# Multiples of 64 bytes for the large tiles, and attention scores, maxima and exponentials signalled by halves

## The chip, the cores and the metric

One core of one Trainium2 chip runs the whole program. TensorE (PE) multiplies, VectorE (DVE), ScalarE (ACT) and GpSimd (POOL) work on tiles in SBUF, which has 128 partitions, and SyncE (SP) issues most transfers. The metric is the device time of one execution in microseconds, as the median of several runs. All times below are in us, unless ns is said.

## What is computed

512 tokens of 1024 features in float32 go through two layers and a second block. A layer is a modulated SwiGLU, a token mix (a gated MLP over tokens, differential attention, and a sparse attention with compressed, selected and window keys) and a second SwiGLU. The second block has a convolution module, a stick-breaking attention and 512 gathered experts.

```python
def _swiglu(h, w_gate, w_up, w_down):
    return (jax.nn.silu(h @ w_gate) * (h @ w_up)) @ w_down

def _masked_softmax(s, mask):
    p = jax.nn.softmax(jnp.where(mask, s, jnp.finfo(jnp.float32).min), axis=-1)
    return jnp.where(mask, p, 0.0)

# in _diff_attention, for each block of 128 queries
    s = jnp.einsum('bhmqd,bhmkd->bhmqk', qi, k).astype(jnp.float32) * scale
    p = _masked_softmax(s, t[:, None] >= pos[None, :])
    a = p[:, :, 0] - lam * p[:, :, 1]
    return jnp.einsum('bhqk,bhkd->bhqd', a.astype(v.dtype), v)
```

## The kernel before

**Stages.** `first_block` (L2168) runs `first_modulation` and then a hardware loop over the two layers: `ffn` 0, `proj`, `rope_gate_cmp`, `soft_attention`, `out_proj` "1", `ffn` 1. The second block is `proj2`, `convs`, `stick_attention`, `out_proj` "2"; then `peer` computes keys and reads 512 experts by gathers of 1 MB, and a matmul at L2126 sums them (its moving tiles are `g_ring` and `xT`). Each stage is a block in which every engine runs its own program, held together by semaphores.

**Products.** The float32 weights come as rows of 128x1024 into `wraw` (two slots), ACT rounds them to `whi` (L251), POOL puts the rest in `wlo` (L255), with four slots each. Activations are split likewise into a high and a low tile of 128 x 8 x 512 (`f_hh`/`f_hl`, `p_hh`/`p_hl`, `o_yh`/`o_yl`; L409 and L412, or L389 and L398), all in the rounded 4-byte format fp32r. `Stream.products` (L258) then makes three matmuls for each 128x128 of weights, high by high (L262), high by low (L263) and low by high (L264), where the 128x512 activations are the moving operand. `ffn` does so for 22 pairs of gate and up columns (`f_ps`, 8 slices of 128 each) and for 8 output columns of the second product over 22 slices (`f_psD`, which reads `f_ah`/`f_al` and a part that was kept, `f_ahe`/`f_ale`). Other matmuls take plain float32 (`p_psT` at L696, with `p_wt` as the moving tile, and L2126).

**Places.** `nc.sbuf_tensor` places tiles one behind the other in a partition, each start rounded up to 32 bytes, and frees them when their stack of contexts closes. `const` starts at byte 16,512; behind it come `xT`, `q1`, `eps`, `zero`, `wraw`, `whi`, `wlo` and `rstd` (L2145 to 2154), in the first block `crow`, `par`, `mod`, `gain`, `raw`, `lam` (L2172 to 2177), and then the tiles of the stages: in `ffn` `f_ah`, `f_al`, `f_ahe`, ..., `f_hh`, `f_hl`, or `z`, `tok`, ..., `p_hh`, `p_hl`. `xT` starts at 21,888, `whi` at 47,424, `wlo` at 63,808, `par` at 86,336, `mod` at 89,440, `gain` at 89,728, `raw` at 89,824 and `lam` at 90,112. The second block's tiles start behind `rstd`, without those of the first.

**Attention.** `soft_attention` runs 48 steps g: 6 tiles (2 of the differential, 4 of the sparse attention) of 8 steps, step u of a tile with query block i = u // 2 and so with n = 128 (i + 1) keys. PE computes the scores of two halves h (two maps or two heads) into a slot of `a_psS` (L969), adds the mask (L972) and counts `a_s`; DVE takes the negated maxima of both halves in one reduction (L1120) and counts `a_nm`; ACT takes the exponentials half by half with their sums (L1073) and counts `a_e`; DVE weighs the probabilities (L1128 to 1139); PE transposes them (L984), ACT copies the transposed ones to `a_pt` (L1085), and PE multiplies them with the values. There are two slots of scores: PE waits for both exponentials of step g - 2 before it writes those of g. On ACT, step g's exponentials stand ahead of step g - 2's copies.

Of the kernel before, what the change touches and what calls it, by code (L numbers as in the profile page):

```python
# [15 lines left out]
F32 = mybir.dt.float32  # L16
# [3 lines left out]
ALU = mybir.AluOpType  # L20
ACT = mybir.ActivationFunctionType
X = mybir.AxisListType.X

P = 128
# [19 lines left out]
C_IDENT, C_ONES, C_BLK, C_MASK, C_ROTD, C_ROTN = 0, 128, 256, 384, 512, 640  # L44
C_CADD, C_CMUL, C_LAM, C_STRICT, C_BLK256, C_INVC, C_IOTA = 768, 892, 1016, 1020, 1148, 1276, 1308
C_SCALE = 1324
C_ALL = 1340

C_COSD, C_SIND, C_COSN, C_SINN = 0, 512, 1024, 1536


P_BADA, P_NG, P_LNG, P_BS, P_SUBG, P_LAMV, P_PE, P_ALL = 0, 72, 96, 352, 608, 609, 737, 769

Q_CAW, Q_CAB, Q_NG, Q_NB, Q_PSC, Q_CCW, Q_L1G, Q_L1B, Q_FG, Q_ALL = 0, 62, 64, 66, 68, 70, 76, 84, 92, 100


GU, DQ, DK, NQ, KC, VC, KS, KW, NZ = 0, 2, 4, 6, 10, 12, 14, 15, 16
# [361 lines left out]
def ffn(nc, T, layer, which):  # L419
# [11 lines left out]
    with ExitStack() as ctx:  # L431
# [12 lines left out]
        c3.enter_context(nc.sbuf_tensor("f_hold" + str(which), [P, 2 * (KF - KL), S], F32R))  # L444
        sg = sb("f_sg", [P, 2, S])
        a32 = sb("f_a32", [P, 2, S])
        lt = sb("f_lt", [P, 4])
        some = sb("m_some", [P, 4])
        with ExitStack() as c2:
            hh = c2.enter_context(nc.sbuf_tensor("f_hh" + str(which), [P, KD, S], F32R))  # L450
            hl = c2.enter_context(nc.sbuf_tensor("f_hl" + str(which), [P, KD, S], F32R))
# [8 lines left out]
        with nc.Block() as block:  # L460
# [101 lines left out]
            def _(dve):  # L562
# [13 lines left out]
                if EARLY:  # L576
                    with dve.Fori(0, EARLY) as i:
                        for g in range(2):
                            gated(i, g, ah[:, i * 2 + g], al[:, i * 2 + g])
                            dve.wait_ge(M["m_early"][g], i * 16 + 16)  # L580
                            for h in range(2):
                                mod_dot(nc, T, dve, M, erow[:, g, h], eprod[:, :], some[:, 2 * g + h:2 * g + h + 1],
                                        i * 4 + 2 * g + h)
                        dve.wait_ge(M["m_dot"], i * 4 + 5)
                        nc.vector.tensor_copy(T.raw[:, bass.ds(i * 4 + 16, 4)], some[:, :]).then_inc(M["m_raw"], 1)
                        dve.wait_ge(M["m_raw"], i + 1)
                with dve.Fori(EARLY, KL // 2) as i:
                    for g in range(2):
# [325 lines left out]
def soft_attention(nc, T):  # L914
# [15 lines left out]
    with ExitStack() as ctx:  # L930
# [2 lines left out]
        sb = lambda n, s: ctx.enter_context(nc.sbuf_tensor(n, s, F32))  # L933
        pb = sb("a_p", [P, SLOTS, 2, S])
        PT = sb("a_pt", [P, 2, 2, 2, TT, P])
        nm = sb("a_nm", [P, SLOTS, 2])
        sm = sb("a_sm", [P, SLOTS, 2])
        rc = sb("a_rc", [P, SLOTS, 2])
        cs = sb("a_cs", [P, TT, 2, 32])
        cst = sb("a_cst", [P, 3, TT, 2])  # L940
        ctp = sb("a_ctp", [64, S])
        oT = sb("a_o", [P, 2, S])
        sq = sb("a_sq", [P, 2, S])
# [10 lines left out]
        with nc.Block() as block:  # L954
            @block.tensor
            def _(pe):
                def scores(g):
                    da, t, i, s = place(g)
                    if g >= 2:
                        pe.wait_ge(M["a_e"], 2 * (g - 1))  # L960
                    n = P * (i + 1)
                    for h in range(2):
                        if da:
                            p0, d = 64 * s + 32 * h, 32
                            lhs, rhs = T.z[p0:p0 + d, DQ + t, i * P:n], T.z[p0:p0 + d, DK + t, 0:n]
                        else:
                            p0, d = 64 * h, 64
                            lhs, rhs = T.z[p0:p0 + d, NQ + t, i * P:n], T.z[p0:p0 + d, (KS, KW)[s], 0:n]
                        nc.tensor.matmul(psS[:, g % 2, h, 0:n], lhs, rhs, start=True, stop=True,  # L969
                                         tile_position=(p0, 0))  # L970
                    for h in range(2):
                        mm = nc.tensor.matmul(psS[:, g % 2, h, i * P:n], T.maskb[:, 0:P], T.maskb[:, P:2 * P],  # L972
                                              start=False, stop=True, skip_group_check=True)
                    mm.then_inc(M["a_s"], 1)

                def turn_probs(g):
                    da, t, i, s = place(g)
# [86 lines left out]
            @block.scalar  # L1064
            def _(act):
                def exps(g):
                    da, t, i, s = place(g)
                    n = P * (i + 1)
                    act.wait_ge(M["a_nm"], g + 1)
                    if g >= SLOTS:  # L1070
                        act.wait_ge(M["a_t"], turns(g - SLOTS + 1))
                    for h in range(2):
                        nc.scalar.activation(pb[:, g % SLOTS, h, 0:n], psS[:, g % 2, h, 0:n], ACT.Exp,  # L1073
                                             bias=nm[:, g % SLOTS, h:h + 1], scale=1.0,
                                             accum_out=sm[:, g % SLOTS, h:h + 1]).then_inc(M["a_e"], 1)

                def take_turned(g):
                    da, t, i, s = place(g)
                    v = g // 2
                    if v >= 2:  # L1080
                        act.wait_ge(M["a_pv"], v - 1)
                    for h in range(1 if da else 2):
                        n = turns(g) + h
                        act.wait_ge(M["a_t"], n + 1)
                        nc.scalar.activation(PT[:, v % 2, s, h, 0:i + 1, :].rearrange("p k q -> p (k q)"),  # L1085
                                             psT[:, n % 2, 0:(i + 1) * P], ACT.Copy).then_inc(M["a_te"], 1)

                for g in range(G + 2):
                    t, u = g // U - DA_TILES, g % U
                    nsa = 0 <= t < NSA_TILES  # L1090
                    if g < G:
                        exps(g)
                    if nsa and u == 4:
                        act.wait_ge(M["a_cm"], t + 1)
                        nc.scalar.activation(csv, csv, ACT.Exp).then_inc(M["a_ce"], 1)
                    if g >= 2:
                        take_turned(g - 2)
                    if u == 4 and 1 - DA_TILES <= t <= 0:
                        n = t + DA_TILES - 1
                        act.wait_ge(M["a_o"], n + 1)  # L1100
                        nc.scalar.activation(sq[:, n], oT[:, n], ACT.Square).then_inc(M["b_sq"], 1)
                    if t == 0 and u == 6:
                        act.wait_ge(M["b_sum"], 1)
                        nc.scalar.activation(root[:, :], psC[:, SUM0:SUM0 + 16], ACT.Sqrt,
                                             bias=T.eps[:, 0:1]).then_inc(M["b_root"], 1)

            @block.vector
            def _(dve):
# [7 lines left out]
                def maxima(g):  # L1116
                    da, t, i, s = place(g)
                    n = P * (i + 1)
                    dve.wait_ge(M["a_s"], g + 1)
                    nc.vector.tensor_reduce(nm[:, g % SLOTS], psS[:, g % 2, :, 0:n], X, ALU.max,  # L1120
                                            negate=True).then_inc(M["a_nm"], 1)

                def weigh(g):
                    da, t, i, s = place(g)
# [84 lines left out]
def out_proj(nc, T, at, first, tag):  # L1209

    with ExitStack() as ctx:
# [2 lines left out]
        yl = ctx.enter_context(nc.sbuf_tensor("o_yl" + tag, [P, KD, S], F32R))  # L1214
        acc = ctx.enter_context(nc.sbuf_tensor("o_acc" + tag, [P, S], F32))
        sq = ctx.enter_context(nc.sbuf_tensor("o_sq" + tag, [P, 2, S], F32))
        pre = ctx.enter_context(nc.sbuf_tensor("o_pre" + tag, [P, 1], F32))
        W = Stream(nc, T, M, at)
        ps = ctx.enter_context(nc.psum_tensor("o_ps" + tag, [P, 4, S], F32))
        psN = ctx.enter_context(nc.psum_tensor("o_psN" + tag, [P, S], F32))  # L1220
# [2 lines left out]
        with nc.Block() as block:  # L1223
# [9 lines left out]
            @block.scalar  # L1233
            def _(act):
                W.ahead(act=act)
                for k in range(KD):
                    nc.scalar.activation(yh[:, k], T.y[:, k], ACT.Copy).then_inc(M["x_hi"], 1)
                W.round(act, 0, 3)
                if first:
                    nc.scalar.activation(pre[:, :], T.eps[:, 0:1], ACT.Sqrt).then_inc(M["o_pre"], 1)  # L1240
                for o in range(KD):
                    n = o + 4
                    if n < ends:
                        W.round(act, n // 4, n % 4)
                    if first:
                        Q.square(act, o, M["o_res"])
                if first:
                    Q.root(act)
# [890 lines left out]
def build(nc, d):  # L2139
# [3 lines left out]
    with ExitStack() as ctx:  # L2143
# [1 line left out]
        T.const = sb("const", [P, C_ALL])  # L2145
        T.xT = sb("xT", [P, KD, S])
        T.q1 = sb("q1", [P, Q_ALL])
        T.eps = sb("eps", [P, 2])
        T.zero = sb("zero", [P, P])
        with ExitStack() as cw:  # L2150
            T.wraw = cw.enter_context(nc.sbuf_tensor("wraw", [P, 2, D], F32))
# [16 lines left out]
def first_block(nc, T):  # L2168

    with ExitStack() as c1:  # L2170
        s1 = lambda n, s: c1.enter_context(nc.sbuf_tensor(n, s, F32))
        T.crow = s1("crow", [P, D])  # L2172
        T.par = s1("par", [P, P_ALL])
        T.mod = s1("mod", [P, 72])
        T.gain = s1("gain", [P, 24])
        T.raw = s1("raw", [P, 72])
        T.lam = s1("lam", [P, 2])
        first_modulation(nc, T)
        with nc.Fori(0, L) as layer:
            ffn(nc, T, layer, 0)  # L2180
            with ExitStack() as c2:
                s2 = lambda n, s: c2.enter_context(nc.sbuf_tensor(n, s, F32))
                T.z = s2("z", [P, NZ, S])
                T.tok = s2("tok", [P, TT, NTOK])
                T.kcmp = s2("kcmp", [P, 64])
                T.vcmp = s2("vcmp", [64, P])
                T.maskb = c2.enter_context(nc.sbuf_tensor("maskb", [P, 2 * P], BF16))
                T.rope = s2("rope", [P, 4 * S])
                proj(nc, T, layer)
                T.y = s2("y", [P, KD, S])  # L2190
                rope_gate_cmp(nc, T, layer)
                soft_attention(nc, T)
                out_proj(nc, T, layer * LAYER_T + FFN_T + PROJ_T, True, "1")
            ffn(nc, T, layer, 1)
# [151 lines left out]
```

## Time and profile before

| | us |
|---|---|
| median of three runs | 4209.27 (4205.86 to 4209.38) |
| the profiled execution | 4210.44 |
| its span in the trace | 4208.7 |

| stage, us of the span | layer 1 | layer 2 |
|---|---|---|
| `ffn` 0 | 50 to 420 | 1223 to 1597 |
| `proj` | 433 to 503 | 1610 to 1704 |
| `soft_attention` | 623 to 782 | 1800 to 1962 |
| `out_proj` "1" | 783 to 835 | 1960 to 2011 |
| `ffn` 1 | 840 to 1207 | 2020 to 2393 |

`first_modulation` is the 50 us ahead of it all, `proj2` runs from 2406 to 2496, `out_proj` "2" from 2660 to 2700, and the experts from 2894 to the end. In the profile, an engine's busy time counts its instructions, "x" is how many, PEld is the weight load that stands ahead of each matmul, and a granted clock of 1.00 is the higher level of TensorE's clock, 0.50 the lower. TensorE is pipelined: a matmul's duration is longer than the time from its start to the next one's.

### The profile page before, as it was taken

The numbers are of one execution on the slowest core, as the hardware profiler recorded it, in microseconds if no ns is written. First come the engines' busy times: TensorE is split into PE (matmuls) and PEld (weight loads), VectorE is DVE, ScalarE is ACT, GpSimd is POOL, SyncE is SP. The second block draws the span as 40 slices with busy tenths as digits, with TensorE's granted clock in tenths as the row PEclk, the third lists the DMA queues.
The fourth block names the chain that finished last, engine by engine and source line by source line (L and its number), as shares of the span: only waits on it lengthen the run. The fifth ranks groups of instructions, "written<-read, shape, count | busy, mean of one in ns | idle before, by whom it ended". The sixth has DMA issues, their size and how long they took to land. (4 is left out here: it accounts for less than half of the span.)

```text
span 4208.7 us, 44381 instructions
## 1 busy us (share of the span) xinstructions
PE 3548.1 (84%) x13472; PEld 2349.3 (56%) x13472; DVE 2197.6 (52%) x4380; ACT 1234.4 (29%) x2245; POOL 1628.3 (39%) x1127
## 2 busy tenths in 40 slices
PE   6999988899989999888999994795777777786877
PEld 4888745588868887556788772472332333332332
DVE  5535246433336452364333326377666676666766
ACT  3332215433233322144333224322222221221221
POOL 3446310244545464201344443133443443443442
PEclk9999987999999999969999996897988988998988
DMA  5536310122435363100224320026999999999997
GB/s 225 189 117 223 121 45 1 46 90 95 169 131 184 106 241 130 60 1 31 81 96 151 115 81 0 25 85 286 422 422 377 422 422 383 419 422 422 382 422 332
DMA packets 141090, 838.88 MB, mean 199 GB/s; under 512 B 15792, under 2 KB 16432, under 8 KB 63920
## 3 DMA queue, kind: packets, MB, share of 16 engines
q0 software_dynamic: 73728, 536.90, 30.7%
q1 hardware_dynamic: 67248, 300.53, 20.0%
q8 instruction: 63, 1.03, 0.1%
q14 instruction: 51, 0.42, 0.0%
HBM read 835.27 MB, written 2.10 MB: 199 GB/s over the span
## 5 line engine op out<-in xcount | busy, mean ns | idle before, releaser
L255 POOL TENSOR_TENSOR wlo<-wraw,whi 128x1024 fp32r<-128x1024 f32 x341 | 861.6, 2531 | 1416.4 <-ACT whi L251 1416.1
L2126 PE MATMUL g_psF<-g_ring,g_diagb 128*128 128x512 f32 x1792 | 849.9, 635 | 342.0 <-ACT g_diagb L2104 342.0
L2126 PEld LDWEIGHTS g_psF<-g_ring,g_diagb 128*128 128x128 f32 x1792 | 360.0, 204 | 834.5 <-issue 426.1
L2063 DVE CUSTOM_DVE_ANT_0 g_prod<-g_ring,g_xrow 128x1024 f32<-128x1024 f32 x448 | 548.9, 1225 | 174.1 <-DMA g_ring<-in_uv,g_ix 152.4
L262 PE MATMUL f_ps<-f_hh,whi 128*128 128x512 f32 x1408 | 559.8, 398 | 47.7 <-DVE f_hl L398 47.7
L251 ACT ACTIVATE whi<-wraw 128x1024 fp32r<-128x1024 f32 x341 | 360.9, 1059 | 806.9 <-DMA wraw<-in_wts 392.6
L263 PE MATMUL f_ps<-f_hl,whi 128*128 128x512 f32 x1408 | 559.0, 397 | 0.0
L264 PE MATMUL f_ps<-f_hh,wlo 128*128 128x512 f32 x1408 | 558.6, 397 | 0.0
L2014 POOL DMA_INDIRECT g_ring<-in_uv,g_ix x448 | 465.9, 1040 | 205.4 <-POOL g_ix L2009 103.9
L570 DVE TENSOR_TENSOR f_a<-f_sg,f_ps 128x512 f32<-128x512 f32 x88 | 60.6, 689 | 533.7 <-PE f_ps L264 512.6
L262 PEld LDWEIGHTS f_ps<-f_hh,whi 128*128 128x128 f32 x1408 | 265.9, 189 | 116.1 <-issue 50.9
L264 PEld LDWEIGHTS f_ps<-f_hh,wlo 128*128 128x128 f32 x1408 | 265.7, 189 | 65.4
L263 PEld LDWEIGHTS f_ps<-f_hl,whi 128*128 128x128 f32 x1408 | 265.8, 189 | 64.8
L2099 ACT ACTIVATE g_dotb<-g_dotb 128x4 f32<-128x4 f32 x128 | 26.3, 205 | 861.9 <-DVE g_dotb L2063 861.9
L2009 POOL COPY g_ix<-idx 128x4 uint32 x128 | 45.8, 358 | 525.9 <-PE g_psF L2126 490.7
L130 DVE CUSTOM_DVE_ANT_0 m_prod<-m_wrow,crow 128x1024 f32<-128x1024 f32 x104 | 181.1, 1741 | 57.8 <-DMA m_wrow<-in_ada 47.5
L262 PE MATMUL f_psD<-f_ah,whi 128*128 128x512 f32 x512 | 202.5, 396 | 0.0
L263 PE MATMUL f_psD<-f_al,whi 128*128 128x512 f32 x512 | 202.5, 396 | 0.0
L264 PE MATMUL f_psD<-f_ah,wlo 128*128 128x512 f32 x512 | 202.5, 396 | 0.0
L2104 ACT ACTIVATE g_diagb<-const,g_wgt 128x128 f32<-128x128 f32 x512 | 163.6, 390 | 42.3 <-DVE g_wgt L2067 41.7
L628 DVE SCALAR_TENSOR_TENSOR xT<-f_psD,mod,xT 128x512 f32<-128x512 f32 x32 | 24.0, 751 | 247.9 <-PE f_psD L264 247.9
L1073 ACT ACTIVATE a_p<-a_psS,a_nm 128x128 f32<-128x128 f32 (+3 forms) x192 | 99.7, 525 | 115.1 <-DVE a_nm L1120 108.3
(362 smaller groups left out, 5418.6 us busy)
## 6 DMA issues: line engine op xcount, KB each, us to landing
wraw<-in_wts SPq DMA_DIRECT2D x344, 512.0 KB, 3.5
m_wrow<-in_ada SPq DMA_DIRECT2D x52, 1024.0 KB, 7.0
m_erow<-in_ada SPq DMA_DIRECT2D x28, 1024.0 KB, 5.2
c_w<-in_w SPq DMA_DIRECT2D x2, 4096.0 KB, 12.2
wrawe<-in_wq SPq DMA_DIRECT2D x16, 512.0 KB, 3.4
g_ring<-in_uv,g_ix POOLq DMA_INDIRECT x448, 18.6
p_wt<-in_wtok SPq DMA_DIRECT2D x2, 3168.0 KB, 12.0
xT<-in_xT SPq DMA_DIRECT2D x1, 2048.0 KB, 12.2
```

What stands on the lines that cost most here:

```text
L130: nc.vector.tensor_tensor_reduce(prod, row, T.crow[:, :], 1.0, 0.0, ALU.mult, ALU.add, out).then_inc(M["m_dot"], 1)
L251: self.nc.scalar.activation(self.T.whi[:, j % 4], self.T.wraw[:, j % 2], ACT.Copy).then_inc(self.M["w_hi"], 1)
L255: self.nc.gpsimd.tensor_tensor(self.T.wlo[:, j % 4], self.T.wraw[:, j % 2], self.T.whi[:, j % 4].bitcast(F32), ALU.subtract).then_inc(self ...
L262: self.nc.tensor.matmul(out, hi, xh, start=first, stop=False)
L263: self.nc.tensor.matmul(out, hi, xl, start=False, stop=False)
L264: return self.nc.tensor.matmul(out, lo, xh, start=False, stop=last)
L570: nc.vector.tensor_tensor(a32[:, g], sg[:, g], ps[:, 2 * g + 1], ALU.mult).then_inc(M["f_prod"], 1)
L1073: nc.scalar.activation(pb[:, g % SLOTS, h, 0:n], psS[:, g % 2, h, 0:n], ACT.Exp, bias=nm[:, g % SLOTS, h:h + 1], scale=1.0, accum_out=sm[: ...
L2014: nc.gpsimd.indirect_dma_start(slots[s * G + k], None, T.d["uv"], bass.IndirectOffsetOnAxis(ap=ix[:, s, k:k + 1], axis=0)).then_inc(M["g_u ...
L2063: nc.vector.tensor_tensor_reduce(prod[:, :], ub[s][k], xrow[:, :], 1.0, 0.0, ALU.mult, ALU.add, dot[:, s, k:k + 1]).then_inc(M["g_dot"], 1)
L2104: nc.scalar.activation(diag[:, s, k], ident, ACT.Copy, scale=wgt[:, s, k:k + 1]).then_inc(M["g_diag"], 1)
L2126: mm = nc.tensor.matmul(psF[:, c], diag[:, s, k], vb[s][k][:, c * S:(c + 1) * S], start=False, stop=False, skip_group_check=True)
```

## The change

Small tiles get longer rows, so that every large tile starts at a multiple of 64 bytes in its partition: `const`, `par`, `q1`, `eps`, `mod`, `gain`, `raw`, `lam`, `tok`, and in the stages `f_lt`, `m_some`, `a_nm`, `a_sm`, `a_rc`, `a_cst` and `o_pre`. Reads of them are cut to the part that is used. In `soft_attention` the score, maximum and exponential of a step are signalled for each half: PE waits for the exponential of its own half, and each mask matmul counts `a_s`; DVE makes two reductions, each with its own wait; ACT waits for each half's maximum.

```diff
-C_ALL = 1340
+C_ALL = 1344
-P_BADA, P_NG, P_LNG, P_BS, P_SUBG, P_LAMV, P_PE, P_ALL = 0, 72, 96, 352, 608, 609, 737, 769
+P_BADA, P_NG, P_LNG, P_BS, P_SUBG, P_LAMV, P_PE, P_ALL = 0, 72, 96, 352, 608, 609, 737, 784
-... Q_FG, Q_ALL = 0, 62, 64, 66, 68, 70, 76, 84, 92, 100
+... Q_FG, Q_ALL = 0, 62, 64, 66, 68, 70, 76, 84, 92, 112
...
-        lt = sb("f_lt", [P, 4])
-        some = sb("m_some", [P, 4])
+        lt = sb("f_lt", [P, 16])
+        some = sb("m_some", [P, 16])
...
-        nm = sb("a_nm", [P, SLOTS, 2])
-        sm = sb("a_sm", [P, SLOTS, 2])
-        rc = sb("a_rc", [P, SLOTS, 2])
+        nm = sb("a_nm", [P, SLOTS, 4])[:, :, 0:2]
+        sm = sb("a_sm", [P, SLOTS, 4])[:, :, 0:2]
+        rc = sb("a_rc", [P, SLOTS, 4])[:, :, 0:2]
...
-        cst = sb("a_cst", [P, 3, TT, 2])
+        cst = sb("a_cst", [P, 4, TT, 2])
...
                 def scores(g):
                     da, t, i, s = place(g)
-                    if g >= 2:
-                        pe.wait_ge(M["a_e"], 2 * (g - 1))
                     n = P * (i + 1)
                     for h in range(2):
+                        if g >= 2:
+                            pe.wait_ge(M["a_e"], 2 * (g - 2) + h + 1)
...
                         mm = nc.tensor.matmul(psS[:, g % 2, h, i * P:n], T.maskb[:, 0:P], T.maskb[:, P:2 * P],
                                               start=False, stop=True, skip_group_check=True)
-                    mm.then_inc(M["a_s"], 1)
+                        mm.then_inc(M["a_s"], 1)
...
                 def exps(g):
-                    act.wait_ge(M["a_nm"], g + 1)
                     if g >= SLOTS:
                         act.wait_ge(M["a_t"], turns(g - SLOTS + 1))
                     for h in range(2):
+                        act.wait_ge(M["a_nm"], 2 * g + h + 1)
...
                 def maxima(g):
-                    dve.wait_ge(M["a_s"], g + 1)
-                    nc.vector.tensor_reduce(nm[:, g % SLOTS], psS[:, g % 2, :, 0:n], X, ALU.max,
-                                            negate=True).then_inc(M["a_nm"], 1)
+                    for h in range(2):
+                        dve.wait_ge(M["a_s"], 2 * g + h + 1)
+                        nc.vector.tensor_reduce(nm[:, g % SLOTS, h:h + 1], psS[:, g % 2, h, 0:n], X, ALU.max,
+                                                negate=True).then_inc(M["a_nm"], 1)
...
-        T.eps = sb("eps", [P, 2])
+        T.eps = sb("eps", [P, 16])
...
-        T.mod = s1("mod", [P, 72])
-        T.gain = s1("gain", [P, 24])
-        T.raw = s1("raw", [P, 72])
-        T.lam = s1("lam", [P, 2])
+        T.mod = s1("mod", [P, 80])
+        T.gain = s1("gain", [P, 32])
+        T.raw = s1("raw", [P, 80])
+        T.lam = s1("lam", [P, 16])
...
-                T.tok = s2("tok", [P, TT, NTOK])
+                T.tok = s2("tok", [P, TT, NTOK + 8])
```

## Rows read from the trace of the kernel before

**Rows 1.** The page: busy us of each engine, share of the span, instructions.
```profile
PE 3548.1 (84%) x13472; PEld 2349.3 (56%) x13472; DVE 2197.6 (52%) x4380; ACT 1234.4 (29%) x2245; POOL 1628.3 (39%) x1127
```
**Rows 2.** By stretch: length, busy PE, PEld, DVE, ACT, POOL, clock, DMA share, GB/s.
```profile
850.00:1200.00 350.00, 350.00 (x1502) 281.32 (x1501) 112.98 (x108) 113.92 (x119) 170.99 (x71) 1.00 0.35 123
2420.00:2494.00 74.00, 74.00 (x328) 61.29 (x327) 10.00 (x15) 15.61 (x15) 35.28 (x15) 1.00 0.34 114
790.00:830.00 40.00, 40.00 (x173) 32.20 (x172) 5.21 (x7) 10.96 (x14) 24.24 (x13) 1.00 0.28 92
2668.00:2696.00 28.00, 28.00 (x125) 23.21 (x124) 3.85 (x6) 3.25 (x4) 9.54 (x4) 1.00 0.11 38
623.00:782.00 159.00, 134.69 (x976) 84.60 (x976) 103.89 (x284) 87.61 (x282) 0.00 (x0) 0.83 0.00 1
```
**Rows 3.** Matmuls of `p_psZ`: count, ns min/median/max, first and last start, forms.
```profile
L262 PE MATMUL p_psZ<-p_hh,whi x256: 399/399/767, 433.0 to 1702.8; 128*128 128x512 f32 x128
...
L263 PE MATMUL p_psZ<-p_hl,whi x256: 392/392/628, 433.6 to 1703.1; 128*128 128x512 f32 x128
...
L264 PE MATMUL p_psZ<-p_hh,wlo x256: 392/394/628, 434.0 to 1703.3; 128*128 128x512 f32 x128
...
L262 PE MATMUL p_psZ<-p_xh,whi x128: 389/389/764, 2406.3 to 2495.6; 128*128 128x512 f32 x128
```
**Rows 4.** By stretch, as Rows 2: the experts, and the start of `ffn` 0.
```profile
3000.00:3200.00 200.00, 150.05 (x321) 63.97 (x322) 135.47 (x306) 44.18 (x117) 89.36 (x101) 0.89 1.01 422
...
49.90:53.30 3.40, 3.40 (x8) 2.72 (x9) 3.33 (x5) 1.44 (x2) 0.00 (x0) 0.50 1.01 424
```
**Rows 5.** Groups by form: busy us, mean ns, idle before, and releaser.
```profile
L262 PE MATMUL f_ps<-f_hh,whi 128*128 128x512 f32 x1408 | 559.8, 398 | 47.7 <-DVE f_hl L398 47.7
...
L262 PE MATMUL f_psD<-f_ah,whi 128*128 128x512 f32 x512 | 202.5, 396 | 0.0
...
L262 PE MATMUL p_psZ<-p_hh,whi 128*128 128x512 f32 x256 | 104.2, 407 | 17.7 <-DVE p_hl L398 17.7
...
L262 PE MATMUL o_ps<-o_yh,whi 128*128 128x512 f32 x192 | 78.4, 408 | 12.2 <-DVE o_yl L412 12.2
...
L2126 PE MATMUL g_psF<-xT,g_diagb 128*128 128x512 f32 x256 | 115.1, 592 | 0.0
...
L696 PE MATMUL p_psT<-p_wt,p_h 128*128 128x512 f32 x128 | 56.2, 592 | 0.0
...
L1120 DVE TENSOR_REDUCE a_nm<-a_psS 128x2 f32<-128x1024 f32 x24 | 29.4, 1224 | 27.5 <-PE a_psS L972 27.4
...
L1120 DVE TENSOR_REDUCE a_nm<-a_psS 128x2 f32<-128x512 f32 x24 | 16.6, 692 | 28.0 <-PE a_psS L972 27.8
...
L1120 DVE TENSOR_REDUCE a_nm<-a_psS 128x2 f32<-128x256 f32 x24 | 10.1, 422 | 25.0 <-PE a_psS L972 25.0
```
**Rows 6.** Line 412 on DVE, columns as Rows 3.
```profile
L412 DVE TENSOR_TENSOR o_yl<-y,o_yh x24: 682/685/693, 782.8 to 2658.5; 128x512 fp32r<-128x512 f32 x24
```
**Rows 7.** Timeline of attention, layer 1: start, length, engine, line, [idle <-releaser].
```profile
743.04 1.22 DVE L1120 TENSOR_REDUCE a_nm<-a_psS 128x2 f32<-128x1024 f32 x1
...
744.17 0.16 DVE L1128 RECIPROCAL a_rc<-a_sm 128x2 f32<-128x2 f32 x1
...
745.63 0.87 ACT L1085 ACTIVATE a_pt<-a_psT 128x384 f32<-128x384 f32 x2
...
746.26 0.96 PE L984 MATMUL a_psT<-const,a_p 128*128 128x128 f32 x7 [1.43 <-ACT a_pt L1085]
```
**Rows 8.** Waits of PE, 623 to 782: us in total, times, longest.
```profile
PE a_psT L984 <- ACT a_pt L1085: 13.5, 12, 2.1
...
PE a_psS L969 <- ACT a_p L1073: 0.3, 1, 0.3
```
**Rows 9.** Maxima and exponentials, both layers: idle until this releaser, us, times.
```profile
  DVE a_nm L1120: 108.3, 74
  PE a_psS L972: 85.1, 59
```

More of the change, by code:

```diff
@@ L46 @@
 C_SCALE = 1324
-C_ALL = 1340
+C_ALL = 1344
 C_COSD, C_SIND, C_COSN, C_SINN = 0, 512, 1024, 1536
-P_BADA, P_NG, P_LNG, P_BS, P_SUBG, P_LAMV, P_PE, P_ALL = 0, 72, 96, 352, 608, 609, 737, 769
-Q_CAW, Q_CAB, Q_NG, Q_NB, Q_PSC, Q_CCW, Q_L1G, Q_L1B, Q_FG, Q_ALL = 0, 62, 64, 66, 68, 70, 76, 84, 92, 100
+P_BADA, P_NG, P_LNG, P_BS, P_SUBG, P_LAMV, P_PE, P_ALL = 0, 72, 96, 352, 608, 609, 737, 784
+Q_CAW, Q_CAB, Q_NG, Q_NB, Q_PSC, Q_CCW, Q_L1G, Q_L1B, Q_FG, Q_ALL = 0, 62, 64, 66, 68, 70, 76, 84, 92, 112
 GU, DQ, DK, NQ, KC, VC, KS, KW, NZ = 0, 2, 4, 6, 10, 12, 14, 15, 16
@@ L584, in _ @@
                         dve.wait_ge(M["m_dot"], i * 4 + 5)
-                        nc.vector.tensor_copy(T.raw[:, bass.ds(i * 4 + 16, 4)], some[:, :]).then_inc(M["m_raw"], 1)
+                        nc.vector.tensor_copy(T.raw[:, bass.ds(i * 4 + 16, 4)], some[:, 0:4]).then_inc(M["m_raw"], 1)
                         dve.wait_ge(M["m_raw"], i + 1)
@@ L1216, in out_proj @@
         sq = ctx.enter_context(nc.sbuf_tensor("o_sq" + tag, [P, 2, S], F32))
-        pre = ctx.enter_context(nc.sbuf_tensor("o_pre" + tag, [P, 1], F32))
+        pre = ctx.enter_context(nc.sbuf_tensor("o_pre" + tag, [P, 16], F32))
         W = Stream(nc, T, M, at)
@@ L1239, in _ @@
                 if first:
-                    nc.scalar.activation(pre[:, :], T.eps[:, 0:1], ACT.Sqrt).then_inc(M["o_pre"], 1)
+                    nc.scalar.activation(pre[:, 0:1], T.eps[:, 0:1], ACT.Sqrt).then_inc(M["o_pre"], 1)
                 for o in range(KD):
```

## Prediction, on record before the run

> **What bounds the kernel now.** The first view to read is the page's line of busy time: TensorE is busy for 3548 of 4209 us [rows 1]. That is an average over unlike stages, so the next view is the table by stretch [rows 2]. In a feed-forward stretch (850 to 1200 us) TensorE is busy for all 350.00 us at a granted clock of 1.00, and so it is in the output projection of layer 1 (790 to 830), in the projection of the second block (2420 to 2494) and in its output projection (2668 to 2696). DVE, ACT, POOL and the DMA engines are there busy for between a tenth and two thirds of the time: what counts in these stages is the time from one matmul's start to the next. The column to read is that of the weight loads, one for each matmul: 350.00 / 1501 = 233.2 ns, 40.00 / 172 = 232.6 ns, but 74.00 / 327 = 226.3 ns and 28.00 / 124 = 225.8 ns. All are the three matmuls 128x128 by 128x512 of lines 262 to 264, from the same weight tiles `whi` and `wlo`, and the two output projections even run the same function. The durations say the same: of the projection's three matmuls those of the first block last 399, 392 and 394 ns, those of the second block 389 ns each [rows 3].
>
> What differs is where the moving operand lies. Tiles are placed one behind the other, with starts rounded up to 32 bytes. Counting on from `const` at byte 16,512, `lam` starts at 90,112 and takes 8 bytes; `f_ah`, `z` and every tile behind them in the layer loop then start at 32 past a multiple of 64: `f_ah` 90,144, `f_hh` 188,512, `p_hh` and `o_yh1` 161,440. Those of the second block start at multiples of 64 (`p2_xh` 143,680, `o_yh2` 135,488), as `whi` and `wlo` do everywhere. I take this as the cause: a row of 2048 bytes that begins at an odd multiple of 32 costs 6 to 7 ns more as a moving operand. From 2900 us on, the experts' stage moves 422 GB/s at a DMA share of 1.01 [rows 4]; it is bound by its gathers, holds 31% of the span, and the change leaves its place and code alone.
>
> **Part 1, the padding.** After it the same count gives `f_ah` 90,368, `f_hh` 188,800, `p_hh` and `o_yh1` 161,792, all multiples of 64. The counts come from the groups of line 262, times three for lines 262 to 264 [rows 5]: 1408 of `f_ps`; for `f_psD` 22 slices of 128 x 8 outputs x 4 calls = 704, of which 512 read `f_ah` and the rest the held `f_ahe`; 256 of the first block's `p_psZ`; and of the 192 of `o_ps` the 128 of the layers: (1408 + 704 + 256 + 128) x 3 = 7488. At the start of each of these eight stages, behind a pause, TensorE runs for some 3.4 us at the granted clock 0.50, its lower level, with 8 matmuls in it, 425 ns each [rows 4]; 8 x 8 = 64, with the part at the ends some 90, are counted as gaining nothing. So 7400 matmuls, each x ns shorter. From the durations x is (10 + 3 + 5) / 3 = 6.0; from the stretches 233.2 - 226.3 = 6.9 and 232.6 - 225.8 = 6.8. I take 6.6: 7400 x 6.6 = **49 us**, between 44 and 51. By stage that is 1584 x 6.6 = 10.5 us for each of four feed-forward calls, 2.5 for each projection, 1.3 for each output projection. All of it lies on the path, since TensorE never pauses there. What is late next is the supply of weights: POOL (`wlo`) and ACT (`whi`) have four tenths of their time left or more in [rows 2], and the second block already lives at 226 ns with the same supply.
>
> The Trainium skill speaks against this: "Advanced Engine Details and Errata", section Memory Cachelines, gives SBUF lines of 16 bytes, and says that what costs is leaving a line with fewer than two hits. A contiguous row of 2048 bytes covers 128 whole lines from a start at 32 as from one at 64, and by that rule the sum of this part would be 0. The pairs of stretches in [rows 2] say 6.6 ns; I go by them, and keep the rule as rival C.
>
> Does the padding help anything else? Matmuls of plain float32 show nothing: `p_psT`, whose moving tile `p_wt` lies at an odd multiple of 32, has a mean of 592 ns, and `g_psF` from `xT`, at a multiple of 64, has 592 ns [rows 5]. The split on DVE at line 412 takes 682 to 693 ns, median 685, over all 24 of it, 16 in the layers and 8 in the second block [rows 6]. DMA moves 424 GB/s at 50 us, when it fills `m_erow` (odd multiple of 32), and 422 in the experts' stage [rows 4]. So attention, modulation and the norms get 0 from it, bounded by the spread of 11 ns in 693 at line 412: 1.6% of what TensorE waits for DVE, under 1 us. The padding adds no instruction; `par` and `tok` get longer rows but the same data.
>
> **Part 2, attention by halves.** It takes 96 reductions `a_nm` apart into 192, each waiting for its own mask matmul; ACT's exponential of a half waits for its own maximum, and TensorE writes a half's scores once that half's exponential has read the old ones. No DMA and no queue of SP or POOL is touched.
>
> Price on DVE: a half costs what the row of the same element count shows. Two of 692 for one of 1224 is +160 ns, two of 422 for one of 692 is +152 [rows 5]; the three lie on one line: some 268 ns for every 256 elements, and 155 fixed. Upper bound 96 x 0.155 = 14.9 us. But a next DVE instruction starts 1.13 us behind the start of a reduction of 1.22 [rows 7], so some 0.09 us of the fixed part overlaps with the next, and the price in DVE time is nearer 96 x 0.07 = 6.7 us. Queued behind the second half's wait on DVE are the reciprocal and the weighing of the step before; ACT waits for them through `a_t` only later.
>
> Gain: ACT's first exponential of a step can start one half earlier, 1.224 - 0.692 = 0.53 us at the widest tile and 0.27 at 512 elements. ACT waits 74 times for `a_nm`, 108.3 us in all [rows 9]. But ACT isn't what sets the end: TensorE has 134.7 us of work in the 159 us of this stage in layer 1 [rows 2], and it waits 13.5 us for ACT's turned copies (`a_pt`, 12 times) and only 0.3 us for an exponential's release of the scores [rows 8]. Of those twelve waits I follow one kind [rows 7]: at 743.04 the maximum of the widest step starts, for 1.22 us; behind its two exponentials ACT reaches the turned copies at 745.63, and TensorE starts the next transposes at 746.26, after 1.43 us of waiting for them. With halves the first exponential starts 0.53 us earlier, and so do the copies behind the pair: 0.5 us a tile. There are 4 tiles of this kind in each of 2 layers: 8 x 0.5 = **4 us**. The other waits for `a_pt` stand behind the compressed-key exponential at line 1095 or behind DVE's weighing; the split gives them nothing, or takes 0.07 us. TensorE's added waits are already met where the scores' wait costs 0.3 us. Bounds: -10 (a third of the waiting for `a_pt` of two layers, 2 x 13.5 us) and +8 (6.7 us of DVE time on the path and some serialised heads); I take -4, as in the one place that I could follow to the end.
>
> **The sum.** The profiled execution took 4210.4 us, 1.7 more than its span: 4210.4 - 49 - 4 = 4157.4. It is 1.2 above the median of 4209.3, so the median of the changed kernel is **4156 us**.
>
> **The rivals.**
> B. The alignment does what [rows 2] shows only in part, or the feed-forward is caught by its weight supply, or attention turns slower: half of 49 with no gain in attention is 4209 - 25 = 4184; the whole of 49 with +8 is 4168. For it: the feed-forward has more work beside TensorE than the projection of the second block. Against: POOL is no busier there.
> C. The place is not the cause (by the cacheline rule, or because first and second block differ in something else): only part 2 is left, 4209 - 4 = 4205, from 4199 to 4217. For it: no stretch shows the same code before and behind a shift alone. Against: two pairs of stretches with different work beside them agree to 0.1 ns, and each side agrees within itself to 0.6 [rows 2].
> D. Slower: the fixed 155 ns of the second reduction falls on the path at all 96 steps, because 37 of them start with DVE late and not with TensorE (it waits for scores 59 times of 96 [rows 9]) and each delay is handed through ACT to the transposes: +14.9 us, 4224 if the place costs nothing. It decides only if part 1 brings under 6.5 us, that is, under 0.9 ns a matmul.
>
> **How the numbers follow.** Forecast 0.82, B 0.08, C 0.08, D 0.02. The median of this kernel can be told from no change at about 0.2%, 8.4 us: 4200.9 and 4217.7. Faster takes the forecast, B and a little of C: 0.91; the rest of C is "same", 0.07; D is 0.02. The range: 4156 - 2 (51 for 49) - 6 (-10 for -4) - 3 (what the three runs of before differ by) = 4145, and 4156 + 5 (44 for 49) + 12 (+8 for -4) + 3 = 4176, which takes in the better half of B.
>
> **What the profile after would show.** Weight loads in a feed-forward stretch 226 ns apart rather than 233, and the first block's `p_psZ` at 389 ns; each feed-forward call 10 us shorter, each projection 2.5; the plain float32 matmuls and line 412 unchanged. In attention 192 reductions at 689, 556, 422 and 289 ns, each stage 2 us shorter, and the wait at the widest tile near 0.9 us. The forecast is wrong if the stretches stay at 233 (C), if TensorE there waits for `w_lo` (B), or if TensorE's waiting in attention grows beyond the 13.5 us a layer of now (D).

## The result and the profile after

The changed kernel takes 4177.65 us, median of four runs (4176.14 to 4179.11), beside 4209.33 of the kernel before: a ratio of 0.9924 with a 95% interval of 0.9907 to 0.9942, 32 us faster. It lies 1.6 us above the range of the prediction and 22 above its value. The profiled execution took 4176.38 us, 34.1 less than the one before.

The page's span and busy time, to be read against [rows 1]:

```profile
span 4174.6 us, 44477 instructions
...
PE 3520.0 (84%) x13472; PEld 2351.1 (56%) x13472; DVE 2200.0 (53%) x4476; ACT 1234.4 (30%) x2245; POOL 1630.3 (39%) x1127
```

TensorE has lost 28 us of busy time and the span 34; DVE has its 96 instructions more. The table by stretch, with the columns of [rows 2], in this order: the first product of a feed-forward, its second product, a projection and an output projection of layer 1, the projection of the second block:

```profile
850.00:1050.00 200.00, 200.00 (x884) 165.65 (x883) 68.10 (x55) 73.83 (x76) 90.60 (x39) 1.00 0.31 102
1080.00:1190.00 110.00, 110.00 (x473) 88.48 (x472) 30.29 (x41) 28.17 (x30) 67.68 (x29) 1.00 0.48 175
440.00:510.00 70.00, 70.00 (x303) 56.74 (x302) 9.80 (x14) 18.44 (x21) 32.97 (x14) 1.00 0.45 164
785.00:815.00 30.00, 30.00 (x131) 24.32 (x130) 4.44 (x6) 9.37 (x12) 20.37 (x11) 1.00 0.27 88
2385.00:2455.00 70.00, 70.00 (x310) 57.98 (x310) 9.67 (x14) 14.86 (x14) 33.56 (x14) 1.00 0.36 120
```

The column to read is again the weight loads. The first product has come to 200 / 883 = 226.5 ns, as forecast. The second product has not moved: 110 / 472 = 233.1. The projection (231.8) and the output projection (230.8) stand in between, with one count more or less worth 0.8 and 1.8 ns there. The matmuls of line 262 by tile, with the columns of [rows 3], say the same in durations:

```profile
L262 PE MATMUL f_ps<-f_hh,whi x1408: 387/389/767, 49.5 to 2237.2; 128*128 128x512 f32 x176
...
L262 PE MATMUL f_psD<-f_ah,whi x512: 392/394/398, 291.7 to 2356.1; 128*128 128x512 f32 x171
...
L262 PE MATMUL p_psZ<-p_hh,whi x256: 390/393/767, 426.6 to 1680.2; 128*128 128x512 f32 x128
...
L262 PE MATMUL p_psZ<-p_xh,whi x128: 389/389/764, 2373.1 to 2461.2; 128*128 128x512 f32 x128
```

Only `f_hh` has reached the 389 ns that the second block had all along. All these tiles start at multiples of 64 now, so the start alone was not what counted. The starts of the matmuls one behind the other give exact means: 226.7 ns for `f_ps`, 233.3 for `f_psD` (an alternation of 229 and 238), 232.4 for the first block's `p_psZ` and `o_ps` (a pattern of seven, 241 232 231 232 228 230 233), 226.7 in the second block; 233.3 for all of the first block before. From a stage's first matmul to its last, the four first products took 6.0, 6.9, 6.8 and 6.7 us less, 26.4 in all; the four second products 123.35 us each as before; the layers' projections and output projections changed by 0.3 at most, those of the second block by -1.2 and +1.3. Attention, below, gave 5.1, and the other stages 2.6 together.

Attention took 156.5 and 160.9 us before, 157.0 and 155.3 after. Its stretches before and after, layer 1 and 2, with the columns of [rows 2]; first those of before:

```profile
623.00:779.50 156.50, 134.65 (x976) 84.60 (x976) 103.20 (x283) 87.61 (x282) 0.00 (x0) 0.82 0.00 1
1799.50:1960.40 160.90, 140.48 (x976) 87.96 (x976) 103.29 (x283) 87.35 (x282) 0.00 (x0) 0.78 0.00 1
```

and those of after:

```profile
614.00:771.10 157.10, 137.13 (x976) 85.81 (x976) 105.97 (x331) 87.46 (x282) 0.00 (x0) 0.80 0.00 1
1778.90:1934.20 155.30, 135.74 (x976) 84.76 (x976) 105.96 (x331) 87.45 (x282) 0.00 (x0) 0.81 0.00 1
```

TensorE has the same 976 matmuls in each of the four, but is busy for 134.7 to 140.5 us with them. That goes with the granted clock (0.78 to 0.82): from 20 to 40 us into the stage it is still at 0.50 in layer 2 of before, and at 0.59 to 0.67 in the other three. So the 5.1 us can't be put down to the split: with the padding alone, and the attention of before, the two stages took 156.6 and 156.8 us (below). What TensorE idles here is clearer: 21.9 and 20.4 us before, 20.0 and 19.6 after, as length less busy time in these lines. So are its waits. That of layer 1 for the turned copies, as in [rows 8]:

```profile
PE a_psT L984 <- ACT a_pt L1085: 11.8, 8, 2.0
```

And what kept the maxima and exponentials of both layers waiting, as in [rows 9]:

```profile
  PE a_psS L972: 77.0, 56
  DVE a_nm L1121: 76.2, 55
  PE a_psT L984: 30.9, 21
```

Waits for `a_pt` fell from 12 to 8 and from 13.5 to 11.8 us, in layer 2 from 13.7 to 12.1. ACT's waiting for maxima fell from 108.3 to 76.2 us; but most of that became a new wait, for TensorE to free a slot of probabilities: 30.9 us, where the kernel before had 6.4 in 2 waits. ACT was early, and is now a little earlier. The halved reductions on DVE:

```profile
L1121 DVE TENSOR_REDUCE a_nm<-a_psS 128x1 f32<-128x512 f32 x48 | 30.9, 685 | 26.4 <-PE a_psS L972 26.3
L1121 DVE TENSOR_REDUCE a_nm<-a_psS 128x1 f32<-128x384 f32 x48 | 24.4, 550 | 4.0 <-PE a_psS L972 4.0
L1121 DVE TENSOR_REDUCE a_nm<-a_psS 128x1 f32<-128x256 f32 x48 | 18.1, 419 | 25.2 <-PE a_psS L972 24.8
L1121 DVE TENSOR_REDUCE a_nm<-a_psS 128x1 f32<-128x128 f32 x48 | 11.6, 284 | 22.0 <-PE a_psS L972 22.0
```

685, 550, 419 and 284 ns, within 1.1% of the forecast's 689, 556, 422 and 289 (1.7% for the last). The overlap of one with the next was there as well: DVE's busy time grew by 2.7 us a layer for 48 instructions more, 0.057 us each, where 0.07 was expected.

### The profile page after: what moved, and what is told of

Same layout as the page of the kernel before. It is cut to its first block and busy times, and to the rows that moved or that the text cites. A ratio compares the mean times of both kernels' runs of the same rounds, so it can differ in the third digit from the quotient of the medians.

```text
span 4174.6 us, 44477 instructions
## 1 busy us (share of the span) xinstructions
PE 3520.0 (84%) x13472; PEld 2351.1 (56%) x13472; DVE 2200.0 (53%) x4476; ACT 1234.4 (30%) x2245; POOL 1630.3 (39%) x1127
## 5 line engine op out<-in xcount | busy, mean ns | idle before, releaser
L130 DVE CUSTOM_DVE_ANT_0 m_prod<-m_wrow,crow 128x1024 f32<-128x1024 f32 x104 | 182.7, 1757 | 49.6 <-DMA m_wrow<-in_ada 39.4
L2105 ACT ACTIVATE g_diagb<-const,g_wgt 128x128 f32<-128x128 f32 x512 | 163.6, 390 | 42.3 <-DVE g_wgt L2068 41.6
L1073 ACT ACTIVATE a_p<-a_psS,a_nm 128x128 f32<-128x128 f32 (+3 forms) x192 | 99.7, 526 | 107.6 <-DVE a_nm L1121 76.2
## 6 DMA issues: line engine op xcount, KB each, us to landing
c_w<-in_w SPq DMA_DIRECT2D x2, 4096.0 KB, 12.1
xT<-in_xT SPq DMA_DIRECT2D x1, 2048.0 KB, 12.1
```

What stands on the lines that cost most here:

```text
L130: nc.vector.tensor_tensor_reduce(prod, row, T.crow[:, :], 1.0, 0.0, ALU.mult, ALU.add, out).then_inc(M["m_dot"], 1)
L2105: nc.scalar.activation(diag[:, s, k], ident, ACT.Copy, scale=wgt[:, s, k:k + 1]).then_inc(M["g_diag"], 1)
```

## The experiments

**Theories.** What do `f_hh`, `p2_xh` and `o_yh2` have that `f_ah`, `p_hh` and `o_yh1` have not? Counting on from the tiles' sizes, the distance from the weight tile `whi` to the moving tile (to `wlo` it is 16,384 bytes less), modulo 512:

| moving tile | before | after |
|---|---|---|
| `f_hh` | 288 (233.3 ns) | 0 (226.7) |
| `f_ah` | 224 (233.3) | 384 (233.3) |
| `p_hh`, `o_yh1` | 352 (233.3) | 128 (232.4) |
| `p2_xh`, `o_yh2` | 0 (226.7) | 0 (226.7) |

R: this distance counts. S: the start of the moving tile itself counts, in some finer form (the fast ones start at 320 or 384 modulo 512, the slow ones at 0, 256 or an odd multiple of 32). N: the stage counts, with what runs beside it.

**Everything moved by 32 bytes.** No distance changes, every start does.

```diff
+        sb("gap", [P, 8])
         T.const = sb("const", [P, C_ALL])
```

> The changed kernel with 32 bytes put in front of the first tile, so that every tile of the program, weights and activations alike, moves by 32 bytes and no distance between two tiles changes. Theory R (what counts is the distance between the moving tile and the weight tile): nothing changes; 226.7 ns a matmul for f_ps and for the second block, 233.3 for f_psD, 232.4 for the first block's p_psZ and o_ps; about 4178 us. Theory S (what counts is where the moving tile itself starts, the step of my prediction in a finer form): every moving tile is then at an odd multiple of 32 bytes, so f_ps (4224 x 6.6 = 28 us) and the second block with the experts' keys (some 6 us) go back to 233 ns; about 4212 us.

4173.5 us in one run. The stretches: first product, second product, projection of layer 1, projection of the second block:

```profile
850.00:1050.00 200.00, 200.00 (x884) 165.62 (x883) 66.97 (x54) 72.40 (x74) 89.63 (x38) 1.00 0.31 101
1080.00:1190.00 110.00, 110.00 (x473) 88.50 (x472) 29.50 (x37) 28.29 (x30) 70.00 (x29) 1.00 0.47 167
440.00:510.00 70.00, 70.00 (x303) 56.77 (x302) 9.01 (x12) 17.36 (x19) 32.58 (x14) 1.00 0.44 160
2385.00:2455.00 70.00, 70.00 (x311) 57.96 (x310) 8.89 (x13) 14.32 (x14) 32.74 (x14) 1.00 0.36 118
```

The same counts as in the changed kernel, line for line: 883, 472, 302, 310. At odd multiples of 32 a moving tile is as fast or as slow as at a multiple of 64. S falls, and with it the cause that the prediction named.

**The weights moved on by 384 bytes**, everything behind by 512.

```diff
+            cw.enter_context(nc.sbuf_tensor("wgap", [P, 96], F32))
             T.whi = cw.enter_context(nc.sbuf_tensor("whi", [P, 4, D], F32R))
             T.wlo = cw.enter_context(nc.sbuf_tensor("wlo", [P, 4, D], F32R))
+            cw.enter_context(nc.sbuf_tensor("wgap2", [P, 32], F32))
```

> The changed kernel with whi and wlo moved on by 384 bytes and everything behind them by 512: every moving tile keeps its place modulo 512, and its distance to the weights grows by 128. R: f_psD, which lies at 384 modulo 512 from the weights, comes to 0 and falls from 233.3 to 226.7 ns (-14 us); f_ps goes from 0 to 128 and rises to 232.4 or more (+24 to +28 us); p_psZ and o_ps of the second block too (+3 us); the first block's p_psZ and o_ps come to 256, a distance not seen yet. 4188 to 4198 us. S, or N (what counts is what runs beside the second product, or its long unrolled code): nothing changes, 4178 us.

4183.1 us. First product, second product, projection and output projection of layer 1, projection of the second block:

```profile
850.00:1060.00 210.00, 210.00 (x905) 170.25 (x904) 70.17 (x57) 74.97 (x77) 93.63 (x39) 1.00 0.30 99
1090.00:1200.00 110.00, 110.00 (x487) 91.07 (x486) 29.89 (x37) 29.35 (x31) 72.14 (x30) 1.00 0.48 170
440.00:510.00 70.00, 70.00 (x310) 57.98 (x309) 10.44 (x14) 19.03 (x21) 32.91 (x14) 1.00 0.46 167
785.00:815.00 30.00, 30.00 (x134) 24.86 (x133) 4.43 (x6) 9.37 (x12) 19.39 (x11) 1.00 0.28 92
2390.00:2455.00 65.00, 65.00 (x280) 52.28 (x279) 8.98 (x13) 13.80 (x13) 30.39 (x13) 1.00 0.35 117
```

Fast and slow have changed places: 232.3 ns in the first product, 226.3 in the second, 226.5 and 225.6 in layer 1's projections, 233.0 in the second block. No moving tile changed its place modulo 512, and no stage its neighbours, so N falls too. The projections of layer 1 lie at 256 here and are fast: that is why the total stayed below what was expected, and it points to a period of 256 bytes.

**Two scans**, with gaps ahead of the moving tiles (two of the second scan shown, in units of 4 bytes):

```diff
+        sb("f_gap", [P, (56, 24)[which]])
         ah = sb("f_ah", [P, KL, S], F32R)
...
+        sb("p_gap", [P, 200])
         hh = sb("p_hh", [P, KD, S], F32R)
```

> The changed kernel with a gap in front of the moving tiles of each stage, so that they lie at these distances modulo 2048 from the weights: f_ah of the first feed-forward 1024, of the second 256, f_hh of the first 64, of the second 512, p_hh 32, o_yh of the layers 1536, p2_xh 192, o_yh of the second block 320, e_xh 1600. R with a period of 512: 226.7 ns for the tiles at 512, 1024 and 1536, and more than 230 for all others. R with a period of 2048: none of them at 226.7. S: the tiles at 384 modulo 512 of their own place (1024, 512 and 1536 here) at 226.7; the one at 320 from the weights lies at 192 and is unknown. N: f_psD at 233.3 in both calls.

> Gaps as in scan_1, with the moving tiles at these distances modulo 256 from the weights: f_ah of the first feed-forward 96, of the second 224, f_hh of the first 128, of the second 192, p_hh 160, o_yh of the layers 160, p2_xh 32, o_yh of the second block 224. R with a period of 256: 233.3 ns at 32, 96 and 224, whatever the stage, since f_hh, p_hh and f_ah showed that before; 232.4 or 233.3 at 128 and 233.3 at 192; 160 is new. If the stage and not the distance set the number, f_hh would have its 226.7 and p2_xh its 226.7 here.

4164.6 and 4206.7 us. Of the first scan, `f_hh` at 64, `f_hh` at 512, `f_ah` at 1024, `p_hh` at 32 and `p2_xh` at 192:

```profile
60.00:290.00 230.00, 230.00 (x1007) 188.71 (x1006) 119.85 (x126) 85.96 (x88) 113.31 (x44) 1.00 0.43 151
850.00:1050.00 200.00, 200.00 (x884) 165.58 (x883) 70.42 (x57) 72.37 (x74) 89.53 (x38) 1.00 0.30 99
300.00:400.00 100.00, 100.00 (x443) 82.81 (x442) 59.94 (x66) 27.12 (x29) 67.50 (x26) 1.00 0.63 241
435.00:505.00 70.00, 70.00 (x302) 56.23 (x301) 10.24 (x14) 18.45 (x21) 31.57 (x14) 1.00 0.45 165
2370.00:2440.00 70.00, 70.00 (x302) 56.40 (x301) 8.29 (x12) 13.79 (x13) 33.12 (x14) 1.00 0.33 113
```

Of the second, `f_hh` at 192, `p_hh` at 160 and `p2_xh` at 32:

```profile
850.00:1060.00 210.00, 210.00 (x902) 169.20 (x901) 70.58 (x57) 74.31 (x77) 94.06 (x39) 1.00 0.29 96
440.00:510.00 70.00, 70.00 (x300) 56.27 (x299) 9.72 (x14) 18.76 (x22) 33.59 (x14) 1.00 0.43 159
2410.00:2480.00 70.00, 70.00 (x302) 56.23 (x301) 9.67 (x14) 14.86 (x14) 32.07 (x14) 1.00 0.35 120
```

With the mean times from start to start of these, of the kernels before and after, and of the moved weights, there is one number for each distance modulo 256, whatever the stage (two at 128):

| distance mod 256 | ns | seen with |
|---|---|---|
| 0 | 226.7 | every tile |
| 32 | 233.3 | `f_hh`, `p_hh`, `p2_xh` |
| 64 | 228.9 | `f_hh`, `o_yh2` |
| 96 | 233.3 | `p_hh`, `o_yh1`, `f_ah` |
| 128 | 232.4 or 233.3 | `f_ah`, `f_hh`, `p_hh`, `o_yh`, `p2_xh` |
| 160 | 234.3 | `p_hh`, `o_yh1` |
| 192 | 233.3 | `p2_xh`, `f_hh` |
| 224 | 233.3 | `f_ah`, `o_yh2` |

At 128 the same code took 232.4 in one pass and 233.3 in another. `f_ah` at 256 and 1024, `f_hh` at 512 and `o_yh1` at 1536 were all fast, which settles the period for these tiles. Both periods that the first scan's expectation named were wrong: `f_ah` at 256 was fast, and `f_hh` at 64, with 228.9, was not above 230.

**Only `wlo` moved**, by 128 bytes.

```diff
             T.whi = cw.enter_context(nc.sbuf_tensor("whi", [P, 4, D], F32R))
+            cw.enter_context(nc.sbuf_tensor("wgap", [P, 32], F32))
             T.wlo = cw.enter_context(nc.sbuf_tensor("wlo", [P, 4, D], F32R))
+            cw.enter_context(nc.sbuf_tensor("wgap2", [P, 96], F32))
```

> The changed kernel with 128 bytes more between whi and wlo (and wlo's end rounded up, so that all tiles behind keep their place modulo 512): f_hh and the second block then lie at 0 modulo 256 from whi and at 128 from wlo, f_ah, p_hh and o_yh of the layers at 128 from whi and at 0 from wlo. R1 (a matmul is slowed where the weights that are loaded while it runs lie badly): one in three is slow in f_ps, two in three in f_psD, so 226.7 + 2.2 = 229 and 226.7 + 4.4 = 231 ns. R2 (only the distance to whi counts): 226.7 and 233.3 as now. R3 (all three are slow as soon as one is): 233 in both.

4192.8 us. The first product, the second, and the second block's projection:

```profile
850.00:1060.00 210.00, 210.00 (x911) 171.80 (x910) 71.21 (x58) 75.08 (x77) 94.58 (x40) 1.00 0.30 99
1090.00:1200.00 110.00, 110.00 (x473) 88.52 (x472) 29.19 (x35) 27.68 (x30) 70.51 (x30) 1.00 0.46 168
2400.00:2470.00 70.00, 70.00 (x304) 57.30 (x303) 9.69 (x14) 14.88 (x14) 31.18 (x13) 1.00 0.36 120
```

None of the three theories fits as written. With `whi` at 0 and `wlo` at 128 the mean is 231.1, two slow in three: from the start of line 262 to the next 226.7 ns, of line 263 232.5, of line 264 234.2. Line 262 runs with `whi` while `whi` is loaded again; 263 runs with `whi` while `wlo` is loaded; 264 runs with `wlo` while `whi` is loaded. With `whi` at 128 and `wlo` at 0 all three are slow (232 to 233 for lines 262 and 263, 235 for 264). So a matmul is slow if either the weights that it uses or those loaded for the next one lie badly. The weights that it uses are those loaded during the matmul before it, so a delay carried over from a badly placed load would show the same; no run tells the two apart. That both share the reads of one memory is a reading of this, not shown.

**The two parts one by one**, and the whole once more on the same chip. The padding alone has the attention of before; the split alone has the places of before.

> The changed kernel with the attention as before (one wait, one maximum and one signal a step): the padding alone. By the trace of the changed kernel f_ps gains 4 x 6.6 = 26.4 us and everything else behind lines 262 to 264 next to nothing, so 4209 - 27 = 4182. If the split is worth the 1.7 us a layer by which TensorE's waiting for a_pt fell (13.5 to 11.8, 13.7 to 12.1), the changed kernel is 3.4 us faster than this one; if it is worth the 5 us by which the two attention stages got shorter together, 4183; if it costs what D said, this one is the faster of the two. TensorE waits 12 times a layer for a_pt.

> The kernel before with the attention by halves and every tile at its old place: 4209 - 3.4 = 4206; all matmuls of lines 262 to 264 in the first block at 233.3 ns; TensorE waits 8 times a layer for a_pt, 12 us. D: 4224.

> The changed kernel once more, beside the two that have one part of it each: 4178, as on record.

| kernel | median us | runs | ratio to before (95%) |
|---|---|---|---|
| padding alone | 4177.4 | 4174.4 to 4181.4 | 0.9928 (0.9914 to 0.9941) |
| split alone | 4205.3 | 4194.7 to 4209.8 | 0.9985 (0.9976 to 0.9995) |
| both | 4174.7 | 4171.1 to 4179.2 | 0.9920 (0.9906 to 0.9934) |

Before is 4209.3 beside them. The split alone gives 4.0 us by the medians, 2 to 10 by the interval; on top of the padding 2.7, where the intervals overlap. The median of the split alone is no firm number: five of its eleven runs took 4194.7 to 4199.5 us, at a mean granted clock of 0.913 to 0.914, and six took 4205.3 to 4209.8, at 0.911 to 0.912. The idle time of TensorE in attention varies less from pass to pass. First both layers with the padding alone, then with the split alone, with the columns of [rows 2]:

```profile
616.60:773.20 156.60, 134.67 (x976) 84.58 (x976) 103.22 (x284) 87.64 (x282) 0.00 (x0) 0.82 0.00 1
1780.10:1936.90 156.80, 135.89 (x976) 85.05 (x976) 103.29 (x283) 87.31 (x282) 0.00 (x0) 0.81 0.00 1
624.30:779.20 154.90, 135.81 (x976) 85.21 (x976) 106.06 (x331) 87.28 (x282) 0.00 (x0) 0.81 0.00 1
1800.60:1958.30 157.70, 138.86 (x976) 86.52 (x976) 106.01 (x331) 87.46 (x282) 0.00 (x0) 0.79 0.00 1
```

TensorE idles 21.9 and 20.9 us with the padding alone, 19.1 and 18.8 with the split alone. With the kernels before and after that is, for both layers, 42.3 and 42.8 us without the split, 37.9 and 39.5 with it: the split takes some 3 to 5 us of it away. The padding alone brought 31.9 us where 27 were expected; its interval, 25 to 36 us, takes in both. TensorE's waits for `a_pt` in both layers are 26.5 us in 22 with the padding alone and 23.9 in 16 with the split alone, as in the changed kernel; so the split, not the padding, shortened them (27.2 in 24 before). D, the second reduction's price on the path, falls.

**Every distance at 0.** First by gaps to a multiple of 2048, then with two tiles made 128 bytes longer, which puts every moving tile at a multiple of 256:

```diff
-        some = sb("m_some", [P, 16])
+        some = sb("m_some", [P, 48])
...
-        T.lam = s1("lam", [P, 16])
+        T.lam = s1("lam", [P, 48])
```

> The changed kernel with gaps so that f_ah, f_hh, p_hh and o_yh of the layers, as the second block already does, lie at a multiple of 2048 bytes from the weight tiles. R: every matmul of lines 262 to 264 at 226.7 ns; against the changed kernel 2112 x 6.6 = 13.9 us for f_psD, 1152 x 5.7 = 6.6 us for p_psZ and o_ps of the layers, so 4157 us, what my prediction expected of the change itself. S says the same here, since all of these tiles then start at 384 modulo 512. N: f_psD stays at 233.3, so no less than 4171 us.

> The changed kernel with two tiles made 128 bytes longer, lam and m_some: every moving tile of lines 262 to 264 then lies at a multiple of 256 bytes from the weights, f_hh, p_hh and o_yh of the layers at odd multiples of it. R with a period of 256, as the first scan and the moved weights have it: 226.7 ns in every stage, as with 512; 4176 - 20.5 = 4156 us. R with a period of 512: f_hh at 232 to 233, p_hh and o_yh at 232 or more; 4176 - 14 + 26 = 4188 us.

4156.2 us (4141.6 to 4163.9; ratio 0.9885, 0.9868 to 0.9901) and 4156.1 us (4153.3 to 4160.8; ratio 0.9876, 0.9860 to 0.9893). The stretches of the second: first product, second product and projection of layer 1:

```profile
850.00:1050.00 200.00, 200.00 (x884) 165.62 (x883) 65.14 (x55) 72.51 (x75) 90.67 (x38) 1.00 0.31 102
1080.00:1180.00 100.00, 100.00 (x442) 82.79 (x442) 29.79 (x37) 27.23 (x29) 65.96 (x28) 1.00 0.49 178
440.00:505.00 65.00, 65.00 (x289) 53.81 (x288) 9.01 (x12) 15.68 (x17) 30.21 (x13) 1.00 0.48 172
```

226.5, 226.2 and 225.7 ns; by the starts 226.7 in every stage, to 0.5 ns, the output projections too. From first matmul to last, the twelve stages of the layers together take 47.6 us less than before in this version, and 49.6 in the one at multiples of 2048: the 49 us that the prediction gave the padding. Both versions are faster than the kernel before and, at 4156 beside 4175 to 4178, than the changed one.

## Why the prediction was wrong

**What held.** The reading of the bound: in the stages of lines 262 to 264 TensorE is the path, and each ns of a matmul counts in full; the first products gave 26.4 us where 4224 x 6.6 = 27.9 were forecast. The size of the effect, 6.6 ns, and that it does not go below 226.7. That weights are not late next: with all of it at 226.7 the stretches above still have TensorE busy throughout. The split's size, 4 us forecast and some 3 to 5 by what TensorE idles, and its price on DVE. That the size came out so well is in part luck, for the way to it was followed less well: of the waits of 1.43 us [rows 7], which were to fall to 0.9 in four tiles of a layer, there were two in layer 1, and they became 1.00 and 1.35; three waits of 0.31 us and one of 0.20, which the prediction did not follow, disappeared and made up for it. In the timeline of TensorE after:

```profile
715.86 1.06 PE L984 MATMUL a_psT<-const,a_p 128*128 128x128 f32 x8 [1.00 <-ACT a_pt L1085]
...
739.99 1.06 PE L984 MATMUL a_psT<-const,a_p 128*128 128x128 f32 x8 [1.35 <-ACT a_pt L1085]
```

**The step that failed** is the sentence "I take this as the cause: a row of 2048 bytes that begins at an odd multiple of 32 costs 6 to 7 ns more", and with it the count of 7488 matmuls. [rows 2] showed two pairs of stretches that differ by 6.8 to 6.9 ns, and the start of the moving tile was one thing by which they differ. The distance to the weights, 0 in the second block and 224, 288 and 352 in the first, was another, and the prediction did not list it. The move of everything by 32 bytes shows that the start does nothing, the move of the weights and the scans that the distance decides. What the change did was to bring `f_hh` from 288 to 0 by the sum of its paddings, which was luck, while `f_ah`, `p_hh` and `o_yh1` went from 224 and 352 to 384 and 128, from one bad distance to another: (2112 + 768 + 384) x 6.6 = 21.5 us were forecast there and next to none came. 4156 + 21.5 = 4177.5, beside 4177.65 measured.

Rival C had the right doubt ("no stretch shows the same code before and behind a shift alone"), but not the number: it gave the padding nothing, and 26 us came from the distances that the padding changed. The Trainium skill's "Advanced Engine Details and Errata", section Memory Cachelines, would give a start at 32 the cost of one at 64, and the move by 32 bytes agrees: 883 loads in 200 us in both. It says nothing of the distance between two operands. Rival B named a partial gain, but as half of every stage or as late weights; no case was made of "some tiles reach the good place and others do not", and the range ended 1.6 us below the result for it.

What stays open: why 64 costs a third of the others, why 128 took two values in different passes, and what the weights and the moving operand have in common that makes their distance count. The spread of the version at 2048 (22 us between its runs, granted clock 0.908 to 0.916) was not followed up.

## What to carry to other kernels

Where a profile shows two speeds of one instruction, list everything in which the two places differ, distances between operands too, before one of them is taken as the cause; then move one thing by a gap, and read the cadence by the count of weight loads in a busy stretch: one count in 302 is 0.3% of one stage, where the total time mixes all stages. For these matmuls in fp32r with a moving row of 512, place the moving tile at a multiple of 256 bytes from the weight tile: here that is worth 48 to 50 of 4209 us, of which the change had 26, and two tiles 128 bytes longer brought the rest. A wait that is shortened on an engine that is not the bound can turn into its next wait, as most of ACT's did: of the 32 us that it waited less for maxima, 24.5 came back as waiting for TensorE.

## What was not expected of the hardware

A matmul 128x128 by 128x512 in fp32r started every 226.7 ns where the SBUF distance between the moving rows and the weights was a multiple of 256 bytes, and every 228.9 to 234.3 ns at the other multiples of 32, whatever the tiles' own places. It is enough that the weights loaded meanwhile lie badly (232.5 ns for a matmul whose own weights lay well). The one product in plain float32 whose distance changed shows nothing of it: the transposed projection (`p_psT`), whose moving tile lay at 0 from its stationary one before and after, at 160 in the first scan and at 32 in the second (modulo 256), took 42.72 us from its first matmul to its last in all four.
